# Gaps of 544 and 32 bytes in the on-chip memory layout of a two-block layer kernel

**Profile.** One profiled execution on the slowest core, in us unless ns is written; L12 is line 12 of the kernel. 1 busy time (PEld: TensorE's weight loads), 2 busy tenths in 40 slices (PEclk: granted clock), 3 DMA queues, 4 the chain that ended last, 5 costly groups with the idle time before them and its releaser, 6 DMA issues.

```text
span 2357.1 us, 44764 instructions
## 1 busy us (share of the span) xinstructions
PE 2296.6 (97%) x16568; PEld 2040.9 (87%) x16568; DVE 1750.5 (74%) x2782; ACT 1277.3 (54%) x1949; POOL 30.5 (1%) x71
## 2 busy tenths in 40 slices
PE   7999999999999999999999999999999999999998
PEld 7888988888888768888889998988888899989887
DVE  6898889887988777767667675766676676857666
ACT  5456464454445566446446573654464466646444
POOL 0000000000000000000000000000000000000000
PEclk9999999999999999999999999999999999999999
DMA  8897859977988315765555441555555554515553
GB/s 330 294 330 247 314 196 320 314 252 285 326 315 287 111 61 185 236 201 165 189 187 183 146 156 45 170 186 188 191 174 189 190 174 131 165 39 178 197 188 124
DMA packets 131445, 480.66 MB, mean 204 GB/s; under 512 B 14720, under 2 KB 14896, under 8 KB 130912
## 3 DMA queue, kind: packets, MB, share of 16 engines
q1 hardware_dynamic: 128448, 467.62, 58.4%
q0 software_dynamic: 2848, 10.93, 1.4%
HBM read 477.41 MB, written 1.07 MB: 203 GB/s over the span
## 4 chain that ended last, share of the span: by engine, by line
PE 85%; DVE 5%; ACT 4%; issue 3%; DMA 2%; SPq 0%; DVEq 0%; ACTq 0%; POOLq 0%; POOL 0%
PE bank L604 84%; DMA ring<-weights 2%; ACT work L1456 1%; ACT w_hi L1456 1%; PE bank L633 1%; DVE w_lo L2124 1%; DVE y L2158 1%; ACT h_split L1456 1%; DVE y L2314 1%; PE bank L1259 0%; DVE work L2557 0%; DVE x L2319 0%; ACT y L1456 0%; DVE x L2418 0%; PE bank L895 0%
## 5 line engine op out<-in xcount | busy, mean ns | idle before, releaser
L604 PE MATMUL bank<-h_split,w_hi 128*128 128x256 f32 (+1 forms) x5344 | 1148.9, 335 | 11.6 <-DVE h_split L2204 3.9
L2124 DVE TENSOR_TENSOR w_lo<-ring,w_hi 128x1024 fp32r<-128x1024 f32 x715 | 870.9, 1222 | 332.0 <-ACT w_hi L1456 330.7
L1456 ACT ACTIVATE w_hi<-ring 128x1024 fp32r<-128x1024 f32 x726 | 766.2, 1058 | 608.7 <-PE bank L604 506.1
L604 PEld LDWEIGHTS bank<-h_split,w_hi 128*128 128x128 f32 x5344 | 900.2, 191 | 102.2 <-issue 7.2
L604 PE MATMUL bank<-h_split,w_lo 128*128 128x256 f32 x3896 | 747.8, 283 | 0.5 <-DVE w_lo L2124 0.5
L604 PEld LDWEIGHTS bank<-h_split,w_lo 128*128 128x128 f32 x3896 | 612.1, 191 | 25.3 <-DVE w_lo L2124 0.9
L1456 ACT ACTIVATE work<-bank 128x512 f32<-128x512 f32 (+1 forms) x266 | 154.6, 586 | 323.2 <-PE bank L604 292.1
L604 PE MATMUL bank<-w_hi,act_hi 128*128 128x512 f32 x704 | 275.5, 391 | 0.2 <-DVE act_lo L2226 0.2
L604 PE MATMUL bank<-w_lo,act_hi 128*128 128x512 f32 x704 | 275.0, 391 | 0.0
L604 PE MATMUL bank<-w_hi,act_lo 128*128 128x512 f32 x704 | 274.0, 389 | 0.0
L2158 DVE CUSTOM_DVE_ANT_0 y<-ring,v_first 128x1024 f32<-128x1024 f32 x160 | 189.3, 1219 | 1.8 <-DMA ring<-weights 1.7
(11 more groups left out here) (227 smaller groups left out, 1558.7 us busy)
## 6 DMA issues: line engine op xcount, KB each, us to landing
ring<-weights SPq DMA_DIRECT2D x886, 512.0 KB, 4.9
work<-cmp POOLq DMA_DIRECT2D x8, 512.0 KB, 6.6
sq<-rows POOLq DMA_DIRECT2D x6, 512.0 KB, 7.3
work<-lora POOLq DMA_DIRECT2D x2, 1024.0 KB, 6.0
x<-x_in SPq DMA_DIRECT2D x1, 1024.0 KB, 5.7
out<-y SPq DMA_DIRECT2D x2, 512.0 KB, 2.6
const_sb<-consts POOLq DMA_DIRECT2D x1, 726.0 KB, 8.4
v_first<-c_in SPq DMA_DIRECT2D x1, 512.0 KB, 3.7
```

The costliest lines, as they stand in the source:

```text
L604: return nc.tensor.matmul(out, lhsT, rhs, start=start, stop=stop, skip_group_check=skip)
L1456: return nc.scalar.activation(out, in_, f, bias=bias, scale=scale, **kw)
L2124: tt(w_lo[q % SLOTS][:, :], ring[n % RING][:, c * HALF:(c + 1) * HALF], w_hi[q % SLOTS][:, :].bitcast(F32), ALU.subtract).then_inc(halves_ ...
```

**Timings so far.**

| what | value |
|---|---|
| time, median of three runs | 2358.95 us (2357.87 to 2361.35) |
| span of the profiled execution | 2357.1 us, 44764 instructions |
| TensorE matmul busy | 2296.6 us, 97% of the span, 16568 matmuls |
| TensorE weight load busy | 2040.9 us, 87% |
| VectorE busy | 1750.5 us, 74% |
| ScalarE busy | 1277.3 us, 54% |
| mean granted TensorE clock | 0.996 of full speed |
| chain that ended last, by engine | TensorE 85%, VectorE 5%, ScalarE 4%, issue 3%, DMA 2% |

**Computes.**

```python
def swiglu_ffn(h, w_in, w_out):          # h: 256 x 1024, w_in: 1024 x 5632, w_out: 2816 x 1024
    g, u = jnp.split(h @ w_in, 2, axis=-1)
    return (jax.nn.silu(g) * u) @ w_out

y = swiglu_ffn(h, ffn_w_in[layer, 0], ffn_w_out[layer, 0])
x = gated_post_add(x, y, g[0, 1], mod[:, 0, 2], 0.5)
...
y = short_conv_mixer(...)  # first block, or nsa_mixer; second block: RWKV and mLSTM mixers
```

**Modification.** Two unused tensors are allocated, one of 136 columns (544 bytes per partition) between the weight slots and `h_split`, one of 8 columns (32 bytes) between `act_hi` and `act_lo`. All that is allocated behind them moves by as much. No instruction changes. If tensors lie in the order in which they are declared, `w_hi`, `w_lo`, `h_split`, `act_hi` and `act_lo` all began at one offset modulo 1024 bytes before; after it `h_split` and `act_hi` lie 544 bytes, and `act_lo` 576 bytes, past that of the weight slots. `y_hi`, which the branch products use, lay 32 bytes past it before and lies 608 bytes past it after.

```diff
         w_hi, w_lo = ([sb(f"w_{e}{i}", HALF, F32R) for i in range(SLOTS)] for e in ("hi", "lo"))
+        sb("between_weights_and_h", 136)
         h_split = sb("h_split", 2 * KC * TOK, F32R)
         x, y, sq = sb("x", KC * TOK), sb("y", KC * TOK), sb("sq", KC * TOK)
         act_t, silu_t = sb("act_t", 2 * TOK), sb("silu_t", 2 * TOK)
-        act_hi, act_lo = sb("act_hi", 2 * TOK, F32R), sb("act_lo", 2 * TOK, F32R)
+        act_hi = sb("act_hi", 2 * TOK, F32R)
+        sb("between_hi_and_lo", 8)
+        act_lo = sb("act_lo", 2 * TOK, F32R)
         mods, pre_gain, post_gain = sb("mods", MOD_COLS), sb("pre_gain", 56), sb("post_gain", 48)
```

**Effect.** New time over old: 1.0039, so close to no change.

With the two gaps the kernel takes 2367.35 us (median; 2366.46 to 2368.18) against 2358.41 us for the kernel before in the same series: 1.0039 times as long, 95% interval 1.0027 to 1.0051. That is 8.9 us slower. The spans of the profiled executions differ by 8.1 us, 2365.2 against 2357.1 us, and TensorE's mean granted clock is the same (0.997 against 0.996).

What follows compares the result with a forecast made beforehand. TensorE, busy for 97% of the span, was taken as the bound. 9216 x 1.8 ns = 16.6 us less gave 2342 us, another cause no gain; the likeliest time was put between them at 2350 us, range 2334 to 2363 us.

Steps and rivals of the forecast that it cites:

- no change: The case that the 1.8 ns have another cause, such as other engines or DMA: nothing gained; within 0.2% had chance 0.43.
- this term: On TensorE, 9216 matmuls that move the split activations each lose 1.8 ns: 16.6 us less, 2342 us.
- The 1.8 ns: Gap between linear-product (120.0 ns) and branch-product (118.2 ns) matmuls of 256 columns, possibly from the shared offset.
- all of it on TensorE's own path: The claim that the whole 16.6 us saved on matmuls moving split activations shortens the kernel's time.
- the third of the branch matmuls that read at the shared offset: Branch product: these keep the others' pace within the trace's 10 ns steps, which was said to speak for another cause.
- its wait for a split half: TensorE's waiting for a split weight half, 4.2 us in all before the change.
- The way to the other side: New offsets read worse, each of the 9216 matmuls loses the hoped gain: 2375 us; slower by over 0.2% had chance 0.10.

**Why the prediction was wrong.**

**The main cause.** The kernel got slower by 8.9 us because TensorE's matmuls of 512 columns follow each other more slowly when the activations lie 32 bytes (modulo 256; act_lo 64) past the weight slots: from start to start 233.3 instead of 229.3 ns where the split activations stream past weights, 231.4 instead of 227.8 ns in the output product of the feed-forward parts. Over 5087 matmuls that is 19.4 us (9.73 + 7.44 + 2.22). The matmuls of 256 columns gained 10.4 us and cover only half of it. With weights and activations moved by the same 544 bytes the kernel took 2359.26 us, within the noise of before, so it is the distance between them that costs, not the place. With act_hi and act_lo alone moved it took 2368.96 us, with h_split alone 2361.31: the output product carries most of the net loss, since only h_split's products have a gain to set against theirs.

**Not the splits.** ScalarE and VectorE read and write the same weight slots, so their accesses could have been what the distance disturbs. The traces speak against it. Take the last three matmuls of each run of eight with h_split and 512 columns: those during which neither engine touches a slot went from 226.65 to 233.32 ns (69 and 68 of them), those during which one does throughout from 226.64 to 233.30 (579 each). The splits themselves kept their time, 1058 and 1057 ns a half on ScalarE, 1222 and 1223 on VectorE.

**The step that failed.** I had compared a linear product, whose activations lie at the weights' own offset, at 120.0 ns a matmul, with a branch product in which two of three matmuls read an operand 32 bytes off, at 118.2 ns. If the offset was the cause, I wrote, "the change takes them from each of the 9216 matmuls that move the split activations": 16.6 us less, 2342 us, and 2350 us as the likeliest between that and no change. Three things were wrong in this term. The 1.8 ns had been read from 256-column matmuls only and were put on the 2448 of 512 columns as well, and these lost 4.0 ns each instead. The sum left out the 2640 matmuls in which split activations are the stationary operand (the output product and its like), all of 512 columns; they lost 9.7 us (7.44 + 2.22). And the gain was taken to be "all of it on TensorE's own path": of the 14.6 us by which the pace of the 256-column matmuls rose, 4.3 went into longer waits of TensorE. The timeline of before already had what should have warned me: in the output product 512-column matmuls followed each other every 228 ns, in the input product with the same shared offset every 230. It showed that the rate depends on more than the offset.

**What was right.** The effect on 256-column matmuls was real and of the size forecast: 63 matmuls of a linear product start in 7.34 us instead of 7.56, and over all of them the mean spacing falls from 121.0 to 118.8 ns, 2.2 ns where 1.8 were forecast. I had half dismissed it, because the third of the branch matmuls that read at the shared offset kept the same pace as the others. That inference was unsafe: already in the kernel before, 512-column matmuls with one and the same offset took 226.6 to 233.7 ns by their position in a run, so that a single matmul's pace depends on those before it. Whether this is why that third kept pace was not tried. TensorE was also rightly taken for the bound; its wait for a split half went from 4.2 to only 6.4 us, and all its idle time rose by 2.8 us. The way to the other side that I named, new offsets that are worse for reading, is what happened, but to the 512-column matmuls alone, and with 16.6 us forecast for it where 8.9 were measured; it had a tenth of the chances and lay outside the range.

**What a page made of it.** The Trainium skill, in "SBUF — State Buffer", section "A bandwidth-pool intuition that's wrong (but worth ruling out)", lists for the weight load a "2nd independent read port" beside that of the moving operand. If one takes independent to mean that placement doesn't matter, the time would have stayed at 2358 us. The runs here differ from that reading: 0.3 to 0.4% more with the activations 32 bytes (modulo 256) past the weight slots, and nothing with 256. Whether the two ports are independent otherwise no run here shows.

**What stays open.** That the weight load running beside a matmul and the matmul's own reads get into each other's way is a likely reading, since only the distance between the two operands matters and in the traces a weight load mostly starts 2 to 4 ns after the start of the matmul it runs beside; it was argued and not shown. What distances of 64 or 128 bytes do by themselves was not tried (act_lo lay at 64 after the change, but always next to act_hi at 32), nor what the 32 bytes between act_hi and act_lo do alone.

**What to carry to other kernels.**

In a stream of matmuls that TensorE bounds, the position of the moving operand against the stationary one can be worth some 2% of the time from one matmul to the next: measure it for each column count in use, since here one placement helped 256 columns by 2.2 ns and harmed 512 columns by 4.0 ns. A rate read from one shape should not be put on another, and a sum should cover all matmuls that touch a moved tensor, as stationary operand too. Unrelated tensors that are added to such a kernel should move what lies behind them in steps of 256 bytes (256 and 512 left the time here as it was), or the time may change, here by 0.4%, for no visible reason.

**What the runs showed of the hardware that was not expected.**

A run of eight 512-column matmuls has a settling time, and placement decides whether it settles. This is the mean spacing (ns from start to start) by position in the 306 runs of eight with h_split in the input products, worked out from the start times in the traces:

```
position in the run          1      2      3      4      5      6      7      8
kernel before              232.0  233.7  228.0  231.1  230.0  226.6  226.7  226.6
544 bytes between          233.8  231.7  233.4  234.4  232.2  234.4  232.2  234.4
256 bytes between          231.8  233.8  228.0  231.2  229.9  226.7  226.7  226.7
```

At a distance of 0 or 256 bytes the matmuls are irregular for five positions and then run at a steady 226.6 ns; at 544 bytes they alternate between 232 and 234 ns and never get there. The output product does the same in its 84 runs of 24: 226.5 to 227.2 ns from the sixth matmul on before, and after the change a cycle of about 229, 233 and 231 ns up to its end. For 256 columns it is the steady state of before that is the slow one: 119.9 to 120.1 ns from the third of eight matmuls on, against 116.0 to 118.6 after. The weight loads change with it, in the tile view of `w_lo` (duration ns min/median/max), before:

```profile
L604 PEld LDWEIGHTS bank<-h_split,w_lo x3896: 121/192/337, 20.0 to 2343.5; 128*128 128x128 f32 x195
```

and after:

```profile
L607 PEld LDWEIGHTS bank<-h_split,w_lo x3896: 120/188/330, 20.2 to 2351.5; 128*128 128x128 f32 x195
```

The median load beside a 256-column matmul is 4 ns shorter after the change.

The Trainium skill says in "TensorE: Matmul & The Clock Gate", section "Back-to-back issue gap", that the spacing of matmuls is set by the matmul and the weight load together. The traces fit that as far as the distance between the operands of the two goes: it alone moved the spacing of 512 columns between 229.3 and 233.3 ns. How the two ops share the time they don't show.
